# Prompt tiles 1 and 2 and the 16 sample tokens share each weight while it is first loaded; norm weights move from the weight casts to the transposed rows

**Trace summary.** The page is one execution under the profiler, slowest core; times in us unless marked ns, Lnnn a source line. Parts: engine busy times, 40 slices in busy tenths (PEclk is TensorE's granted clock), DMA queues, the critical chain, the costliest instruction groups (busy, mean ns, idle before and its releaser), DMA issues.

```text
span 2208.9 us, 29725 instructions; the slowest of 8 cores (2177.9 to 2208.9 us)
## 1 busy us (share of the span) xinstructions
PE 2032.5 (92%) x10630; PEld 951.7 (43%) x10630; DVE 1331.2 (60%) x2523; ACT 927.1 (42%) x1858; POOL 487.0 (22%) x1087
## 2 busy tenths in 40 slices
PE   4679988789999689999999999999999999999997
PEld 2334343334544344444444444444444444444443
DVE  6767467664656565456754674556654674567455
ACT  3534354334444234443444444434454344434423
POOL 5123021121331232121412122211412132211000
PEclk9868799989999799999999999999999999999998
DMA  8989888878434696434644454335544454334432
GB/s 264 296 254 251 255 264 270 288 257 309 143 135 161 210 319 225 158 134 154 232 144 152 153 200 146 130 118 189 190 153 162 153 189 165 139 123 172 153 124 107
DMA packets 120180, 422.08 MB, mean 191 GB/s; under 512 B 10088, under 2 KB 44992, under 8 KB 105056
## 3 DMA queue, kind: packets, MB, share of 16 engines
q1 hardware_dynamic: 120032, 420.17, 56.4%
HBM read 366.19 MB, written 53.94 MB: 190 GB/s over the span
## 4 chain that ended last, share of the span: by engine, by line
PE 82%; DVE 7%; DMA 6%; ACT 2%; issue 1%; POOL 1%; SPq 0%; POOLq 0%; DVEq 0%; ACTq 0%
PE pF L830 37%; PE pF L805 21%; PE pM L622 10%; PE pM L659 7%; PE pM L753 4%; DMA wug<-wug_s 2%; PE pT L577 1%; DVE wug L537 1%; DVE act L841 1%; PE pT L596 1%; DMA stg<-w_up 1%; DMA slab<-slab_s 1%; DVE slab L537 1%; DMA stg<-w_gate 1%; DVE acc L836 1%
## 5 line engine op out<-in xcount | busy, mean ns | idle before, releaser
L830 PE MATMUL pF<-hT,wug 128*128 128x512 bf16 x4096 | 947.9, 387 | 35.6 <-DVE wug L537 29.1
L830 PEld LDWEIGHTS pF<-hT,wug 128*128 128x128 bf16 x4096 | 400.4, 99 | 517.9 <-issue 48.8
L805 PE MATMUL pF<-wdn,act 128*128 128x512 bf16 (+1 forms) x2112 | 491.3, 388 | 27.1 <-DVE act L841 25.1
L833 ACT ACTIVATE up_sb<-pF 128x512 f32<-128x512 f32 (+1 forms) x288 | 158.4, 550 | 456.1 <-PE pF L830 451.8
L836 DVE SCALAR_TENSOR_TENSOR acc<-up_sb,cvec,acc 128x512 f32<-128x512 f32 (+1 forms) x288 | 207.2, 720 | 233.3 <-ACT acc L835 232.4
L805 PEld LDWEIGHTS pF<-wdn,act 128*128 128x128 bf16 (+1 forms) x2112 | 207.4, 99 | 285.7 <-issue 59.8
L841 DVE TENSOR_TENSOR act<-pF,gl 128x512 bf16<-128x512 f32 (+1 forms) x288 | 181.6, 631 | 145.4 <-ACT gl L840 121.3
L840 ACT ACTIVATE gl<-acc 128x512 bf16<-128x512 f32 (+1 forms) x288 | 167.3, 581 | 189.3 <-DVE acc L838 188.6
L622 PE MATMUL pM<-slab,hT 128*128 128x512 bf16 x960 | 234.9, 393 | 7.6 <-DVE slab L537 5.6
L811 DVE TENSOR_TENSOR f_acc<-f_acc,pF 128x512 f32<-128x512 f32 (+1 forms) x198 | 135.6, 685 | 143.8 <-PE pF L805 143.8
L838 DVE SCALAR_TENSOR_TENSOR acc<-up_sb,cvec,acc 128x512 f32<-128x512 f32 (+1 forms) x288 | 205.5, 714 | 6.0
(11 more groups left out here) (200 smaller groups left out, 1913.0 us busy)
## 6 DMA issues: line engine op xcount, KB each, us to landing
wug<-wug_s SPq DMA_DIRECT2D x256, 512.0 KB, 4.2
slab<-slab_s SPq DMA_DIRECT2D x72, 1024.0 KB, 6.5
wdn<-wdn_s SPq DMA_DIRECT2D x32, 2048.0 KB, 8.9
x_sb<-xp SPq DMA_DIRECT2D x32, 512.0 KB, 10.9
wug_s<-wug SPq DMA_DIRECT2D x32, 512.0 KB, 8.9
yp<-x_sb SPq DMA_DIRECT2D x32, 512.0 KB, 10.0
stg<-w_up SPq DMA_DIRECT2D x24, 512.0 KB, 7.0
stg<-w_gate SPq DMA_DIRECT2D x24, 512.0 KB, 7.9
```

Of the source, the lines that this page charges most:

```text
L805: op("pe", [lambda e, cc=cc, hs=hs, m=m, cols=cols, pd=pd: e.matmul(pd[:m, :], lhsT=act[:, aslot[g * 8 + cc], cols], rhs=wdn[:, cc, hs], s ...
L830: op("pe", [lambda e, k=k, sl=sl, u=u, pp=pp: e.matmul(pp[:, :nt], lhsT=wug[:, sl, u, k, :], rhs=hT[:, k, :nt], start=(k == 0), stop=(k == ...
L833: op("act", lambda e, upv=upv, PU=PU: e.activation(out=upv[:, 2:2 + nt], in_=PU[:, :nt], func=AF.Copy), [RU, RUP], [RUP], c_act(nt))
```

**Timings so far.**

| | us |
|---|---|
| three runs | 2202.02, 2225.42, 2227.95 |
| median of them | 2225.42 |
| profiled execution: span of its slowest core (core 3), first to last instruction | 2208.9 |
| spans of its eight cores | 2177.9 to 2208.9 |

**Computes.**

```python
h = rms_norm(x, pre_mix_w)
q, k, v, g, bg, cg, hc = split(h @ w_in)              # 7 groups of 512 columns
q = rotary(q); k = rotary(k) * 128 ** -0.5
o, s_new = retention_chunkwise(q, k, v, s_ret)         # carried state, 4 heads of 128
o = rms_norm(o, ret_norm_w) * silu(g)
yc = bg * causal_dwconv(cg * hc, conv_w)               # 3 taps, keeps the last 2 rows
x = x + rms_norm(concat([o, yc]) @ w_out, post_mix_w)
h2 = rms_norm(x, pre_ffn_w)
u = causal_dwconv(h2 @ w_up, ffn_conv_w)               # 3 taps, d_ff 4096
f = (gelu(u) * (h2 @ w_gate)) @ w_down
x = x + rms_norm(f, post_ffn_w)
```

**Modification.**

- Tiles 1, 2 and the sample form one group. `mixer` and `ffn` take a list of tiles: each slab is staged, cast and used for all three before the next, and so is each chunk and each group of w_down. The write-back to scratch stays, and tiles 3 to 8 read it as before.
- Room for the second tile's data is found by sharing memory (`Prog.alias` hands the dependencies over): tile 2's q, k and decayed k lie in `act`, its v and gate in `f_acc`, its z in the FFN's up/acc/gl buffers; in the joint FFN, tile 1's accumulators lie in `slab`, 12 more activation slots in `qT`, `kT`, `kte`, and four more staging buffers in `v_sb`, `gs`, `z`. Therefore tile 3's mixer can't run beside the joint FFN. Rows of a tile lie in nine x_sb slots and, later, in the three staging buffers.
- pre_mix and pre_ffn multiply the transposed rows: the copy in `norm` becomes a tensor_tensor with a broadcast weight. Casts of w_in, w_up, w_gate are plain: two of 1024 columns per slab on VectorE and two on ScalarE; of each w_up/w_gate stage one of 512 columns on each; w_down alternates between them.
- The sample's FFN runs chunk by chunk beside the two tiles: 16 matmuls of 16 columns into the bank `pT`, their convolution once per eight chunks on GpSimd, and its down projection with w_down as the stationary side, 64 matmuls of 16 columns per group into pM[2].
- Six PSUM banks instead of four serve the joint FFN. At the end of every FFN the first four down sums wait with their eighth matmul for the last activation. The last tile's `post` is cut into halves, and the caches are written before it.
- The seven small constant loads are issued from ScalarE's queue, the constants that are needed late come later, and the v slab is the first of w_in.

```diff
-        op("dve", lambda e: e.tensor_copy(out=dst, in_=src), [("pT",)], [tl["hk"][s]], 0.7)
...
+        wk = cvec[:, wc:wc + 8].unsqueeze(2).broadcast_to([128, 8, m])
+        op("dve", lambda e: e.tensor_tensor(out=dst, in0=src, in1=wk, op=ALU.mult), [("pT",), ("cv2",)], [tl["hk"][s]], 1.2)
...
+                if g < 7 or kp >= 2:
+                    cast(slab[:, sl, 2 * kp:2 * kp + 2, :], sa.rearrange("p (k c) -> p k c", k=2), sr, [("slab", sl, 2 * kp), ("slab", sl, 2 * kp + 1)], 1024, None,
+                         "act" if kp % 2 else "dve")
...
                     for kh in range(2):
-                        sa, sr = stage_f32(wv[c // 2][:, 4 * kh:4 * kh + 4, :], 524288, 25.0)
-                        for kk in range(4):
-                            kc = 4 * kh + kk
-                            cast(wug[:, sl:sl + 2, u, kc, :], sa[:, kk * 256:(kk + 1) * 256].rearrange("p (c j) -> p c j", c=2), sr + [("cv2",)],
-                                 [("wug", sl, u, kc), ("wug", sl + 1, u, kc)], 256, pfw(kc), "dve")
+                        sa, sr = stage_f32(wv[c // 2][:, 4 * kh:4 * kh + 4, :], 524288, 45.0)
+                        for q in range(2):
+                            cast(wug[:, sl + q, u, 4 * kh:4 * kh + 4, :], sa.rearrange("p (k c j) -> p c k j", k=4, c=2)[:, q], sr,
+                                 [("wug", sl + q, u, kc) for kc in range(4 * kh, 4 * kh + 4)], 512, None, "act" if q else "dve")
...
+        def dec_chunk(c, sl):
+            g, cc = divmod(c, 8)
+            base = 0
+            RD = ("pT",)
+            for u in range(2):
+                o = base + u * 128 + cc * 16
+                op("pe", [lambda e, k=k, u=u, o=o: e.matmul(pTf[:, o:o + 16], lhsT=wug[:, sl, u, k, :], rhs=hT_s[:, k, :], start=(k == 0), stop=(k == 7)) for k in range(8)],
+                   [("hT_s",)] + [("wug", sl, u, k) for k in range(8)], [RD], 8 * 0.027)
...
         for c in range(32):
             g, cc = divmod(c, 8)
             sl = load_ug(i, c)
...
+            for tl in prompts:
...
+            if dec:
+                dec_chunk(c, sl)
             if cc == 0 and g > 0:
-                down(g - 1)
+                for tl in prompts:
+                    down(tl, g - 1, False)
+                if dec:
+                    down_dec(g - 1)
...
+    groups = [tiles[:3]] + [[tl] for tl in tiles[3:]]
...
+    P.alias(SLABK, FAK)
...
+    mixer(groups[1])
+    for n in range(1, len(groups)):
+        ffn(groups[n])
+        if n + 1 < len(groups):
+            mixer(groups[n + 1])
...
+    at = tot[("M", 0)]
+    span[("F", 0)] = (at, tot[("F", 0)])
+    at += tot[("F", 0)]
+    span[("M", 1)] = (at - 25.0, tot[("M", 1)])
+    at += tot[("M", 1)] - 25.0
```

More of the change, by code:

```diff
@@ L88, in add, with alias @@
         return idx
+    def alias(self, old, new):
+        deps = set()
+        for k in old:
+            if k in self.last_w:
+                deps.add(self.last_w[k])
+            deps.update(self.readers.get(k, ()))
+            deps |= self.pend.get(k, set())
+        for k in new:
+            self.pend[k] = self.pend.get(k, set()) | deps
     def order(self, span):
@@ new lines, in mixer @@
+        first = i == 0
+        for tl in tls:
+            for s in range(tl["ns"]):
+                if first:
+                    ld = {1: 80.0 if s == 0 else 62.0 - s, 2: 44.0 - s, 0: 39.0}[tl["t"]]
+                else:
+                    ld = 30.0 - s
+                m = tl["msz"][s]
+                dma(xa(tl["slots"][s])[:m, :], tl["xsrc"][s], [], [("x", tl["slots"][s])], ("x", tl["slots"][s]), m * 4096, lead=ld)
+            if not first:
+                tab0 = tl["tab0"]
+                dma(cs, rot_s[:, tab0:tab0 + 4], [("rot_s", n) for n in range(tab0, tab0 + 4)], [("cs",)], ("cs",), 4 * 65536, lead=20.0)
@@ L848, in ffn @@
                 load_dn(i, g, 0)
-        down(3)
+        if last:
+            cache_out(ccp, cfp, zh, "zh", halo_f, "halo_f", "p", 0)
+        if dec:
+            down_dec(3)
+            cache_out(ccs, cfs, zh_s, "zh_s", halo_s, "halo_s", "s", 1)
+        for n, tl in enumerate(prompts):
+            down(tl, 3, n == 0)
     def cache_out(cc_o, cf_o, zb, zk, hf, hfk, tag, rows):
@@ L862, in cache_out @@
             dma(cc_o[r].rearrange("(j p) -> j p", p=128), t_[:4, (2 + r) * 128:(3 + r) * 128], [("hc_sb", rows)], [], ("so", tag), 2048)
[L865 removed]
+    groups = [tiles[:3]] + [[tl] for tl in tiles[3:]]
     wide[0] = True
[L867 removed]
+    mixer(groups[0])
     wide[0] = False
[L870 to L873 removed]
@@ L874, in build_program @@
-    for i in range(NTL):
-        ffn(tiles[i])
-        if i + 1 < NTL:
-            mixer(tiles[i + 1])
-        else:
-            P.stage = "end"
-            cache_out(ccp, cfp, z, "z", halo_f, "halo_f", "p", 0)
-            cache_out(ccs, cfs, z_s, "z_s", halo_s, "halo_s", "s", 1)
-    tot = P.prog
-    span = {"init": (-200.0, 1.0), "rot": (-30.0, 20.0), ("M", 0): (-100.0, tot[("M", 0)])}
-    wins = []
-    for i in range(NTL):
-        if tiles[i]["t"] == 0:
-            continue
-        fs, ms = [i], []
-        j = i + 1
-        while j < NTL:
-            ms.append(j)
-            if tiles[j]["t"] != 0:
-                break
-            j += 1
-        if i > 0 and tiles[i - 1]["t"] == 0:
-            fs = [i - 1, i]
-        wins.append((fs, ms))
@@ new lines, in build_program @@
+    SLABK = [("slab", a, k) for a in range(2) for k in range(8)]
+    FAK = [("faccA", s, h) for s in range(4) for h in range(2)]
+    AX = [("act", k) for k in range(NACT, 2 * NACT)]
+    for q, n in enumerate(("qTB", "kTB", "kteB")):
+        P.alias(four(n), [("act", k) for k in range(4 * q, 4 * q + 4)])
+    P.alias(four("vB", "gsB") + [("rotb", 0), ("rotb", 1)], [("facc", s, h) for s in range(4) for h in range(2)])
+    P.alias(four("zB") + [("kteS", 0), ("qTS", 0), ("kTS", 0), ("csS",)], [(n, b) for n in ("upsb", "acc", "gl") for b in range(2)])
@@ new lines, in build_program @@
+    P.alias([("pt", q) for q in range(14)] + [("inv_f",), ("pos_fp",), ("T1", 0), ("T1", 1)] + [("T2", q) for q in range(5)], [("wdn", q) for q in range(8)])
+    P.alias([("vS", 0), ("gsS", 0)], [("wdn", 7)])
+    P.alias(SLABK, FAK)
+    P.alias(four("qT", "kT", "kte"), AX)
+    P.alias(four("v"), [("stg", 3)])
+    P.alias(four("gs"), [("stg", 4)])
+    P.alias(four("z"), [("stg", 5), ("stg", 6)])
+    P.alias(RTMP, DT)
+    P.alias([("csB",)], [("junk",)])
+    phase[0] = "F0"
+    ffn(groups[0])
@@ new lines, in build_program @@
+    P.alias(AX, four("qT", "kT", "kte"))
+    P.alias(FAK, SLABK)
+    P.alias([("stg", 3)], four("v"))
+    P.alias([("stg", 4)], four("gs"))
+    P.alias([("stg", 5), ("stg", 6)], four("z"))
+    P.alias(DT, RTMP)
+    for k in range(3):
+        P.alias([("stg", k)], [("x", 9 + k)])
+    mixer(groups[1])
[3 more added lines that the diff above has]
+            mixer(groups[n + 1])
+    tot = P.prog
+    span = {"init": (-200.0, 1.0), "rot": (70.0, 20.0), ("M", 0): (0.0, tot[("M", 0)])}
@@ L915, in build_program @@
+    at = tot[("M", 0)]
[3 more added lines that the diff above has]
+    at += tot[("M", 1)] - 25.0
+    for n in range(1, len(groups)):
+        ftot = tot[("F", n)]
+        mtot = tot.get(("M", n + 1), 0.0)
+        w = ftot + mtot
+        span[("F", n)] = (at, w)
+        if mtot:
+            span[("M", n + 1)] = (at - 5.0, 0.82 * w)
         at += w
-    span["end"] = (at, 1.0)
     P.est = P.order(span)
```

614 lines of the change are left out of this document (371 added, 243 removed).

**Estimate beforehand.** Transfers, cast waits and a low clock bound the first 804 us, TensorE the rest. Joint mixer 200 + joint FFN 370 + tile 3's mixer 107 = 677, −130 with the end: span 2079, time 2095 us, range 2045 to 2170.

**Effect.** The edit saved 4.2% of the run time.

The changed kernel takes 2118.8 to 2122.7 us, the kernel before on the same chip 2197.4 to 2228.0: a ratio of **0.9583** (95% interval 0.9479 to 0.9687), faster by 4%. Forecast were 2095, with a range of 2045 to 2170. (One further execution took 2499.97 us with one die at a granted clock of 0.80; both kernels have such executions, and all times here are of the others.)

A forecast was written before the change was run, and what follows sets the result against it.

The forecast's parts named there:

- Where the gain is: Whole program: the gain lies in the first 804 us, which become 677 (−127); later windows stay at 244 us.
- TensorE 350, ratio 1.045, 370 in all: Joint FFN: 350 us of TensorE work, times 1.045 gives 366, plus 4 for the first activations: 370.
- Staging rival: Joint FFN: shared casts still set the pace, TensorE at 0.87, FFN 404 us, total 2144; chance 0.19.
- Clock rival: Joint stage: the clock stays at 0.81 throughout, total 2205, within 2%; chance 0.08.
- Queues rival: Joint FFN: SP's fixed order makes staging lose its lead, 152 us more, total 2247; chance 0.05.
- Joint mixer, "I take 200: 25 us for chains": From 0 to the first joint FFN matmul: floor 175 us, 25 more for retention chains, 200 in all.
- Tile 3's mixer, "Together 107": Mixer standing alone after the joint FFN: 72 us TensorE work, 16, 8, 10 and 1 of waits; bounds 90 to 125.
- all but 1: Start of tile 3's mixer: tile 2's down projection, 14 us, covers the first slab's late load except 1 us.
- End, "I take both as nothing": Later windows: late eighth matmul saves at most 4 to 5 us each, longer copies cost VectorE 4; both counted as nothing.
- 12 becomes 9: Closing work after the last FFN: halved `post` and earlier cache writes cut 12 us to 9.
- Median: From span to time: the span lies 16.5 us below the runs' median, so span 2079 gives 2095.
- Signs of being wrong: First FFN matmul after 230, FFN waits, clock near 0.8, over 125 us in tile 3's mixer, later windows not 244.

The follow-up runs named there:

- the pair of 2083 and 2064 us: Changed kernel with all PSUM banks for tile 3's mixer, its early first slab, late loads, hc and C between retention chunks: 2064, 2065, 2083 twice; ratio 0.9402.

**Why the prediction was right, and where its steps were not.**

- **Where the gain is** held in part. Of the 92 us between the two spans 59 lie in the first 804 us (tile 3's window starts at 745), where I had 127; the other 33 lie in the later windows and the last FFN, where I had nothing. The joint FFN, by which the weights are shared, did what was forecast: its working (TensorE 350, ratio 1.045, 370 in all) measured 363. No ratio applies: from the sixth chunk on TensorE has no idle time, and the 13 us over 350 lie ahead of that. VectorE at 223 and ScalarE at 181 lie beside it, as costed (240).
- **Staging rival**: fell. Seven buffers and 191 GB/s kept ahead, even with the heavy casts (the run without the norm part). No run takes the additional staging buffers or PSUM banks away from the joint FFN, so their share in its pace isn't shown.
- **Clock rival**: as a lasting state it didn't come in the times given: 0.99 from 229 to 592. As a passing one it is real: the pair of 2083 and 2064 us prices it at 19 us, and 103 us at 0.81 make 103 × 0.19 = 20. It stands in the kernel before, too: the earlier trace rows are of core 3, and core 1 of the same execution, at 0.97 in that window, ends at 2198.5 us instead of 2208.9. The five executions of the kernel before in which every core has a mean clock of 0.964 or more take 2195 to 2198 us, and against these the change brings some 76 us, 3.5%. The Trainium skill ("TensorE: Matmul & The Clock Gate", Part 1, "Seeing it yourself") has the clock at 13/16 once three cores of a die run dense matmuls, as long as the load lasts. The changed kernel's profiled execution contradicts it, with all eight cores at 0.99 to 1.00 from 229 to 592; of the thirteen profiled executions nine show no 0.81 on any core and four show it on two cores of one die; the execution of 2499.97 us, four cores of one die at mean clocks of 0.80 to 0.81, looks like it.
- **Queues rival**: no trace of it; L1018's waits are 8.6 us in all.
- **Joint mixer, "I take 200: 25 us for chains"**: mis-sized. TensorE's work was right: busy time times granted clock, stage by stage, sums to 161 from 15 us on, against 159. What stands beside it is 53 us, not 25: 35 idle and about 18 lost to the lower clock, 10 of these in the retention stretch. The run with hc and C in between took 14 back.
- **Tile 3's mixer, "Together 107"**: mis-sized by 46, and my upper bound of 125 with it. Work 72 was right (busy times clock: 75). Idle is 61 us, and 17 more go to the clock, for which the sum had nothing. By its terms, each the length of its window less TensorE's work in it: the first slab's "all but 1" is 17, because the load is issued behind the closing of all four accumulator rows, in SyncE's order behind a y store and w_down, and the first two slabs then land in 13 and 17 us beside them; q, k, v and g, with no term, have 7; retention with hc, C and B has 28 instead of 10; output projection and closing have 26, near the 16 + 8 I had. The banks bear on the term for retention, which I had not seen: all of them took 13 us from the closing and 15 from retention.
- **End, "I take both as nothing"**: right for the longer copies (the windows are 238 without them, too), wrong for the eighth matmul and the row buffers: the five windows are 30 us shorter. I had seen that a window holds 4 to 5 us of idle time and dropped it; the half clock behind the stop, 1.7 us more, I had not seen, and the row buffers not at all. "12 becomes 9" didn't come: from the last matmul to the end it's 13 us (10 without the held-back matmul), while the last FFN became 3 shorter.
- **Median**: the 16.5 us from the profiled span to the median did not carry over; after the change they are 4. They came from the scatter of three runs: with the fourth (2197.4) the median of the kernel before is 2213.7, 5 above its span.
- **Signs of being wrong**: two that the prediction named came, more than 125 us in tile 3's mixer and windows that are not 244 long; the first FFN matmul, at 229, stayed just under the 230 of a third. Two of its sums are off without bearing on the time: 350/0.87 is 402, not 404, and a pair of chunks has 350/16 = 22 us of matmuls, not 25.

The errors were +75 in mixers that stand alone, −37 in windows and FFN and −12 in the way from span to median, so a total within 26 us owes much to luck.
